# Modulation rows of the gate phases as split products, their parts made by GpSimd

**Profiler page.** How to read it: one execution, slowest core, us unless ns; L and a number is a source line. 1 busy time by engine, 2 the same in 40 slices (tenths; PEclk the granted TensorE clock), 3 DMA queues, 4 the chain that set the end, 5 groups by cost and what they waited for, 6 DMA issues and landing times.

```text
span 2265.1 us, 31519 instructions
## 1 busy us (share of the span) xinstructions
PE 2231.6 (99%) x12816; PEld 2174.0 (96%) x12816; DVE 1374.7 (61%) x2288; ACT 884.2 (39%) x1226; POOL 713.9 (32%) x310
## 2 busy tenths in 40 slices
PE   8999999999999999999999999999999999999998
PEld 4988899999999999999999998999999999999998
DVE  6589855768757656533476687888365244443246
ACT  4587863344111111232353545654443323111134
POOL 3500021542121021332553545542353334121232
PEclk9999999999999999999999999999999999999999
DMA  9323233341433233433343454352343143321323
GB/s 306 120 76 106 96 129 138 127 152 63 134 109 125 94 98 112 132 129 103 112 140 122 150 171 136 130 198 80 124 155 131 56 135 126 112 75 56 102 94 121
DMA packets 211697, 276.12 MB, mean 122 GB/s; under 512 B 4776, under 2 KB 194784, under 8 KB 211040
## 3 DMA queue, kind: packets, MB, share of 16 engines
q1 hardware_dynamic: 183056, 224.36, 30.1%
q10 hardware_dynamic: 26768, 40.30, 5.1%
q0 software_dynamic: 1728, 9.44, 1.0%
HBM read 245.76 MB, written 28.32 MB: 121 GB/s over the span
## 4 chain that ended last, share of the span: by engine, by line
PE 85%; DVE 6%; issue 3%; ACT 2%; POOL 2%; DMA 1%; SPq 0%; ACTq 0%; POOLq 0%; DVEq 0%
PE bank L1042 82%; PE bank L1072 1%; DVE y L2142 1%; PE bank L1097 1%; POOL acc L2682 1%; POOL w_lo L2665 1%; ACT w_hi L1488 1%; DMA mod_stage<-in_l_mod_w 0%; DMA raw<-in_l_ffn_w_out 0%; DVE hid_lo L2465 0%; DVE pool_sum L2551 0%; DVE w_lo L2217 0%; PE bank L1117 0%; DVE y L2127 0%; DVE y L2485 0%
## 5 line engine op out<-in xcount | busy, mean ns | idle before, releaser
L1042 PE MATMUL bank<-mv_hi,w_hi 128*128 128x384 f32 (+2 forms) x2736 | 925.4, 338 | 7.6 <-ACT y L1808 4.1
L1042 PE MATMUL bank<-mv_lo,w_hi 128*128 128x384 f32 (+2 forms) x2736 | 918.4, 336 | 0.0
L1042 PE MATMUL bank<-mv_hi,w_lo 128*128 128x384 f32 (+2 forms) x2736 | 918.2, 336 | 0.0
L2665 POOL TENSOR_TENSOR w_lo<-raw,w_hi 128x2048 fp32r<-128x2048 f32 x106 | 491.4, 4641 | 1167.3 <-ACT w_hi L1488 1099.6
L1042 PEld LDWEIGHTS bank<-mv_hi,w_hi 128*128 128x128 f32 x2736 | 515.2, 188 | 14.0 <-issue 8.7
L1042 PEld LDWEIGHTS bank<-mv_lo,w_hi 128*128 128x128 f32 x2736 | 515.3, 188 | 0.8
L1042 PEld LDWEIGHTS bank<-mv_hi,w_lo 128*128 128x128 f32 x2736 | 515.1, 188 | 0.0
L1488 ACT ACTIVATE w_hi<-raw 128x2048 fp32r<-128x2048 f32 x159 | 299.6, 1908 | 393.1 <-DMA raw<-in_l_ffn_w_out 219.5
L1042 PE MATMUL bank<-hid_hi,w_hi 128*128 128x384 f32 (+2 forms) x1056 | 361.5, 342 | 6.4 <-DVE hid_lo L2465 3.1
L2485 DVE TENSOR_TENSOR y<-y,bank 128x384 f32<-128x384 f32 (+2 forms) x480 | 258.6, 553 | 160.3 <-PE bank L1042 160.3
L1042 PE MATMUL bank<-hid_hi,w_lo 128*128 128x384 f32 (+2 forms) x1056 | 355.7, 337 | 0.0
(11 more groups left out here) (163 smaller groups left out, 1831.5 us busy)
## 6 DMA issues: line engine op xcount, KB each, us to landing
raw<-in_l_ffn_w_in SPq DMA_DIRECT2D x92, 1024.0 KB, 5.1
raw<-in_l_ffn_w_out SPq DMA_DIRECT2D x46, 1024.0 KB, 4.9
raw<-in_l_mod_w SPq DMA_DIRECT2D x42, 1024.0 KB, 5.1
residual<-y ACTq DMA_DIRECT2D x10, 1536.0 KB, 6.9
x_old<-residual ACTq DMA_DIRECT2D x10, 1536.0 KB, 7.0
raw<-in_l_w_in SPq DMA_DIRECT2D x8, 1024.0 KB, 5.5
mod_stage<-in_l_mod_w SPq DMA_DIRECT2D x6, 1024.0 KB, 12.3
raw<-in_l_w_out SPq DMA_DIRECT2D x6, 1024.0 KB, 5.4
```

The costliest lines, as they stand in the source:

```text
L1042: last = pe.matmul(out, w, x, start=start and n == 0, stop=stop and n == len(steps) - 1)
L2665: pool.tensor_tensor(w_lo[:, slot(w), :], raw[:, q % 2, :], w_hi[:, slot(w), :].bitcast(F32), ALU.subtract).then_inc(w_lo_pool, 1)
```

**Old kernel.**

| | us |
|---|---|
| median of 3 runs | 2267.27 |
| lowest, highest | 2267.06, 2269.76 |
| profiled execution, its own time | 2266.86 |
| its span | 2265.1 |
| TensorE busy | 2231.6 (99%) |
| VectorE busy | 1374.7 (61%) |
| ScalarE busy | 884.2 (39%) |
| GpSimd busy | 713.9 (32%) |

**Task.**

```python
def modulation(cond, w, b):
    m = jax.nn.silu(cond) @ w + b                 # cond: c or c_ctx; w: 1024 x 6144
    return jnp.split(m[:, None, :], N_MOD, axis=-1)

def rglru_direction(u, wa, ba, wx, bx, lam, h0, reverse):
    ...
    r = jax.nn.sigmoid(ra + ba.astype(jnp.float32))       # ra, ix: blocks of 256 x 256
    i = jax.nn.sigmoid(ix + bx.astype(jnp.float32))
    log_a = -LRU_C * r * jax.nn.softplus(-lam.astype(jnp.float32))
    a = jnp.exp(log_a)
    b = jnp.sqrt(-jnp.expm1(2.0 * log_a)) * (i * u32)
    a_cum, b_cum = lax.associative_scan(_lin_combine, (a, b), reverse=reverse, axis=1)
    h = a_cum * h0.astype(jnp.float32)[:, None, :] + b_cum
    ...
```

**Change tried.** In the gate phases the row product becomes a split product. GpSimd makes both parts of the modulation granule: it copies it, rounded, into a slot of `w_hi` and subtracts into `w_lo` (`row_split`). The slot is that of the next granule that is not split yet (`ROW_SLOT_OF`, out of `BEHIND_ROW`). cond is split once into `cond_parts`, 128 x 4 per k tile: two high columns, two low ones. TensorE then makes 16 products of 256 columns, and gets four rows. ScalarE copies four rows, and the turn becomes a float32 product with a constant 4 x 2 matrix that adds high and low rows (`C_FOLD`), in front of the second fill instead of behind the last. The granule that shares the slot is split behind the row product: its high part by ScalarE in front of Exp, its low part by VectorE behind the convolution, in pairs 1, 2, 3, 4, 5 and 7. Modulation 14 is loaded one place earlier than branch 1, 15 in front of branch 2.

```diff
-               ("branch", 0): (12, 13), ("gates", 3): (13, 14), ("branch", 1): (14, 15), ("branch", 2): (15, 16),
+               ("branch", 0): (12, 13), ("gates", 3): (13, 15), ("branch", 1): (15, 16),
...
-            units += gate_units(n, j) + [("row", m, 0, 0)] + FILLS[n, j] + [("turn", m, 0, 0)]
+            units += gate_units(n, j) + [("row", m, 0, 0)] + FILLS[n, j][:1] + [("turn", m, 0, 0)] + FILLS[n, j][1:]
...
+BEHIND_ROW = {1: 4, 2: 5, 3: 6, 4: 7, 5: 8, 7: 9}
+ROW_SLOT_OF = [BEHIND_ROW.get(i, BEHIND_ROW.get(i + 1)) for i in range(2 * NLB)]
...
-                        sp.wait_ge(p_freed, UNIT["turn", MOD[before], 0, 0] + 1)
+                        sp.wait_ge(p_ready, UNIT["turn", MOD[before], 0, 0] + 1)
...
                 if kind == "row":
-                    row_product(bank[P_BANK[p]][0:2, 0:2 * P], n).then_inc(p_ready, 1)
+                    pe.wait_ge(row_parts, n - FIRST_MODS + 1)
+                    s = slot(ROW_SLOT_OF[n - FIRST_MODS])
+                    for i in range(2 * KT):
+                        v = slice(i // 2 * 2 * P, (i // 2 + 1) * 2 * P)
+                        last = pe.matmul(bank[P_BANK[p]][0:4, 0:2 * P], cond_parts[:, i // 2, :], (w_hi, w_lo)[i % 2][:, s, v],
+                                         start=i == 0, stop=i == 2 * KT - 1)
+                    last.then_inc(p_ready, 1)
...
-                        last = pe.transpose(bank[P_BANK[p]][:, 2 * c:2 * c + 2], row[:, c * P:(c + 1) * P], const[0:2, 0:2])
+                        last = pe.matmul(bank[P_BANK[p]][:, 2 * c:2 * c + 2], row[:, c * P:(c + 1) * P],
+                                         const[0:4, C_FOLD:C_FOLD + 2], start=True, stop=True)
...
+                evacuate_row(FIRST_MODS + pair)
+                if pair in BEHIND_ROW:
+                    act.wait_ge(p_ready, UNIT["row", FIRST_MODS + pair, 0, 0] + 1)
+                    split_hi(BEHIND_ROW[pair])
                 for d in range(2):
                     col = 8 * d + pair
                     act.activation(lru_a[:, d, :], lru_a[:, d, :], ACT.Exp, scale=neg_rate[:, col:col + 1]
...
-                    for w in NEXT_GRANULES["gates", (2 * n + j - 1) // 2, 1 - j] if s else []:
-                        split_lo(w)
+                    if 2 * n + j in BEHIND_ROW:
+                        split_lo(BEHIND_ROW[2 * n + j])
...
+            def row_split(i):
+
+                q, w = Q["mod", 0, FIRST_MODS + i], ROW_SLOT_OF[i]
+                src = raw[:, q % 2, :]
+                pool.wait_ge(raw_landed[q % 2], LANDED[q])
+                pool.wait_ge(*released(w - 3))
+                if i and ROW_SLOT_OF[i - 1] == w:
+                    pool.wait_ge(p_ready, UNIT["row", FIRST_MODS + i - 1, 0, 0] + 1)
+                link(pool.tensor_copy(w_hi[:, slot(w), :], src))
+                pool.tensor_tensor(w_lo[:, slot(w), :], src, w_hi[:, slot(w), :].bitcast(F32), ALU.subtract
+                                   ).then_inc(row_parts, 1)
...
-            for k in range(KT - 1):
-                store_h(k)
+            link(pool.tensor_copy(cond_parts[:, :, 0:2], cond[:, :, :]))
+            link(pool.tensor_tensor(cond_parts[:, :, 2:4], cond[:, :, :], cond_parts[:, :, 0:2].bitcast(F32), ALU.subtract))
+            for i in range(2 * NLB):
+                row_split(i)
+                if i:
+                    store_h(i - 1)
```

More of the change, by code:

```diff
@@ L60 @@
 EDGES = [(w, w // 2, w // 2 - 1) for w in WINDOWS]
-NC = C_EDGE + sum(a + b for _, a, b in EDGES)
+C_FOLD = C_EDGE + sum(a + b for _, a, b in EDGES)
+NC = C_FOLD + 2
 NPOS = 4 * GRID_H + 4 * GRID_W
@@ L691 @@
 DVE_SPLITS = [*[WEIGHT["w_out", i] for i in range(2, 6)], WEIGHT["gate", 0, 0], WEIGHT["up", 0, 0]]
-ON_DVE = sorted([0, 4, 5, 6, 7, 8, 9, *DVE_SPLITS, *HALVES, *AFTER_POOL, LAST_SPLITS[-1]])
+ON_DVE = sorted([0, *BEHIND_ROW.values(), *DVE_SPLITS, *HALVES, *AFTER_POOL, LAST_SPLITS[-1]])
 ON_POOL = [w for w in range(len(WEIGHT)) if w not in ON_DVE]
@@ L759, in program @@
     cond = place("cond", [P, KT, 2], F32, region(KT * 2 * 4))
+    cond_parts = place("cond_parts", [P, KT, 4], F32R, region(KT * 4 * 4))
     modv = place("modv", [P, 2, 48, 2], F32, region(2 * 96 * 4))
@@ L788, in program @@
         w_hi_ready = sem("w_hi_ready")
+        row_parts = sem("row_parts")
         w_lo_dve, w_lo_pool = sem("w_lo_dve"), sem("w_lo_pool")
@@ L1213, in unit @@
                     pe.wait_ge(p_freed, UNIT["row", n, 0, 0] + 1)
-                    row = raw[0:2, Q["mod", 0, n] % 2, :]
+                    row = raw[0:4, Q["mod", 0, n] % 2, :]
                     for c in range(2):
-                        last = pe.transpose(bank[P_BANK[p]][:, 2 * c:2 * c + 2], row[:, c * P:(c + 1) * P], const[0:2, 0:2])
+                        last = pe.matmul(bank[P_BANK[p]][:, 2 * c:2 * c + 2], row[:, c * P:(c + 1) * P],
+                                         const[0:4, C_FOLD:C_FOLD + 2], start=True, stop=True)
                     last.then_inc(p_ready, 1)
@@ L1633, in evacuate_row @@
                 act.wait_ge(p_ready, p + 1)
-                act.activation(raw[0:2, Q["mod", 0, m] % 2, 0:2 * P], bank[P_BANK[p]][0:2, 0:2 * P], ACT.Copy
+                act.activation(raw[0:4, Q["mod", 0, m] % 2, 0:2 * P], bank[P_BANK[p]][0:4, 0:2 * P], ACT.Copy
                                ).then_inc(p_freed, 1)
@@ L1712, in gates @@
                     u_split_hi(n + 1, 1)
-                evacuate_row(FIRST_MODS + pair)
                 for d in range(2):
@@ L1728, in _ @@
                         evacuate(fill)
-                    take_turn(FIRST_MODS + 2 * n + j)
-                    split_next(("gates", n, j))
+                        if fill == FILLS[n, j][0]:
+                            take_turn(FIRST_MODS + 2 * n + j)
+            split_next(("gates", NLB - 1, 1))
             for n in range(1, 4):
@@ L2697, in _ @@
             split_lo(1)
+            pool.wait_ge(cond_ready, 1)
             pool.wait_ge(lam_inverse, 1)
@@ L2768, in _ @@
             upto(ENDLESS)
-NEXT_GRANULES = {("rec", 0): [], ("rec", 1): [2, 3], ("gates", 0, 0): [4], ("gates", 0, 1): [5], ("gates", 1, 0): [6],
-                 ("gates", 1, 1): [7], ("gates", 2, 0): [8], ("gates", 2, 1): [9], ("gates", 3, 0): [],
-                 ("gates", 3, 1): [10], ("branch", 1): [11], ("branch", 2): [12], ("branch", 3): [13]}
+NEXT_GRANULES = {("rec", 0): [], ("rec", 1): [2, 3], ("gates", 3, 1): [10], ("branch", 1): [11], ("branch", 2): [12], ("branch", 3): [13]}
 WEIGHTS = set(WEIGHT.values())
@@ L2855, in constants @@
         edge += [w / (w - t) for t in range(1, right + 1)]
-    out = np.concatenate([np.eye(P), np.tile(np.array(edge)[None], (P, 1)), emb(GRID_H), emb(GRID_W)], axis=1)
+    fold = (np.arange(P)[:, None] % 2 == np.arange(2)[None]).astype(np.float32)
+    out = np.concatenate([np.eye(P), np.tile(np.array(edge)[None], (P, 1)), fold, emb(GRID_H), emb(GRID_W)], axis=1)
     return np.ascontiguousarray(out.astype(np.float32))
```

**After the run.** Slower: a run takes 1.4% more time than it did.

The changed kernel took 2299.24 us in the median, the kernel before in the same session 2267.16 us: 1.0137 times as long, 95% interval 1.0121 to 1.0153, so 32.1 us slower. The forecast was 2305 us, slower, with a range of 2272 to 2322. The profiled execution of after has a span of 2297.6 us, that of before 2265.1: 32.5 us more.

A forecast was written before the change was run, and what follows sets the result against it. It took VectorE, held by GpSimd, to pace the gate phases: five periods, 127.8 us, plus 5 x 6.9, then ScalarE's loop, put branch 1 at 353.9, 37.8 us later; 2266.86 + 37.8 gave 2305 us, range 2272 to 2322.

The forecast's parts named there:

- Who pays for B: Gate phases: GpSimd's time on the parts is added to VectorE's, which has no room in the first five periods.
- B: GpSimd's time for one row's parts: copy 2.3 us plus subtraction 4.63 us, together 6.9 us a row.
- Row 0 costs nothing: Before the first recurrence step VectorE idles 4.44 us, so the first row's parts cost 0 and the step stays at 129.1.
- the prediction's 127.8: Five periods of VectorE's own work between recurrence steps, 26.6 or 24.0 us each, without GpSimd's blocking.
- 305.6 + 7 x B: The sum for the start of branch 1 in us, with B the blocking a row.
- only part blocks: Rival, gate phases: copy free or GpSimd slips under the scans, B 3.5 to 4.6; 2272 to 2290 us, chance 0.18.
- The loop of the last pairs: Pairs 6 and 7, paced through ScalarE: step 6 to its scans' end 11.1 + 6.9 us, then 15.8 to branch 1.
- The row product is not late: Gate phases: the parts are done before TensorE's row product, which waits for banks ScalarE empties late; no cost.
- The row product: TensorE's 16 products of 256 columns take 1.9 us instead of 3.55; net gain 1.5 us a row, lost in waits.
- GpSimd is starved: Rival: VectorE's bursts hold GpSimd off; beyond 16 us a row each further us costs 7; 2326 at 19, chance 0.07.
- TensorE stays the bound: Rival: VectorE runs beside GpSimd; 7 x 1.5 us gain less 1.9 in the tail is 8.6 us, 2258.7; chance 0.13.
- Nothing new binds later: Behind the start of branch 1, the last scans are covered by two branch granules; no further cost.

The follow-up runs named there:

- e1: The changed kernel, but GpSimd makes the parts of row 0 only; rows 1 to 7 multiply what stands in the slots: 2265.49 us, 0.9985 of the kernel before.
- e5: The changed kernel with each GpSimd rounding copy of the parts made twice: 2312.59 us, 1.0200 of the kernel before.
- e2: The changed kernel's new order, but rows as float32 products of the raw granule and no parts by GpSimd: 2272.20 us, 1.0017 of the kernel before.
- e7: The changed kernel with ScalarE rounding granules, no low part, 8 products a row, turned-row copy before the last square roots: 2263.15 us, 0.9979 of the kernel before.
- e10: e7 without its altered ScalarE order in the last pair: 2266.63 us, 0.9999 of the kernel before.
- e4_loads_ahead: The changed kernel with the loads of modulation 11 and 13 in front of gate granules 2 and 3: 2303.91 us, 1.0155 of the kernel before.
- e3: The changed kernel with GpSimd's rounding copy for every row, but its subtraction for row 0 only: 2272.69 us, 1.0019 of the kernel before.
- e9_fill: The changed kernel with GpSimd's copy and subtraction after the first row replaced by three constant fills of w_hi: 2269.09 us, 1.0007 of the kernel before.

**Why the prediction was right, point by point.**

- **Who pays for B: right.** VectorE's operations on two tiles stood still while GpSimd read. VectorE's busy time grew by 41.6 us, of GpSimd's 8 x (1.90 + 4.62) = 52.2 us. e1 takes the cause away and the loss goes with it; in e5 one more copy of 1.9 us a row costs 1.9, of it 1.6 by held operations.
- **"Row 0 costs nothing": right.** Its parts, made from 111.61 to 118.20 us, hold two products of VectorE (6.31 us for the two at 114.50, 1.36 each before), and the idle time in front of the first step takes that: 2.84 us in place of 4.44. The step starts at 130.00 and not at 129.06, but for another reason. It is released by ScalarE's square root, and e2, e7 and e10, in which GpSimd makes no parts at all, start it later still, at 130.72, 130.42 and 130.40. GpSimd's operation on lam that started at 94.08 us before starts at 94.88, so 0.8 us of the 0.9 were there before any part was made. Where they come from is open.
- **B itself: the term that was too large.** The prediction had 6.9 us a row, of it 2.3 for the copy. The copy took 1.90 us where nothing held it (at 111.61 us); that is 0.4 x 7 = 2.8 us of the sum. The rest is that the two engines don't exclude each other to the full: the five distances from the first step to step 5 add up to 156.1 us, 28.3 over the prediction's 127.8, so B was 5.7 us, 0.9 less than 6.52. Instead of 5 x 6.9 = 34.5 us the distances cost 28.3, and step 5 started at 286.12, not at 291.4. The prediction's own line, 305.6 + 7 x B, gives 345.2 with this B, and 346.1 with the 0.9 us of the later first step; measured 346.49.
- **The number: nearer than its parts.** Branch 1 started 7.4 us earlier than forecast (346.49 for 353.9). The 2.1 us by which the span grew further behind it weren't in the sum and took some of that back, so the time is off by 5.8. For its own mechanism the prediction had 2302 to 2321 us; 2299.24 lies under that and is inside only the wider range. Its 2272 for "only part blocks" doesn't follow from B of 3.5 to 4.6 either, which gives 2281 to 2289.
- **The loop of the last pairs: right.** From the start of step 6 to the end of its scans: forecast 18.0 us, measured 16.8 (313.78 to 330.54), again by B. From there to branch 1: forecast 15.8, measured 15.95.
- **"The row product is not late": wrong, without effect.** Two rows were (12.2 us with a third), because SP's queue held their loads behind gate granules. The prediction looked at ScalarE and the turn but not at what SP has in front of that load. The wait was off the path here (e4_loads_ahead), but in e5, where the parts come later still, it isn't.
- **The row product: right.** 16 products start 0.1145 us apart, 1.83 us at full clock, forecast 1.9. It didn't matter, as forecast: TensorE's gain went into its waits. But it idled only 29.4 us more in all, not 40 to 55, and the longest of the waits were for GpSimd's parts (12.2 us), not for lru_a (6.7).
- **"Only part blocks": fell.** The copy holds VectorE (e3). Its price alone is 1.0 us a row and not 1.9; that part of it falls where TensorE would set the pace anyway, as in e1's second window, is my reading and wasn't tested.
- **"GpSimd is starved": fell.** VectorE held GpSimd off for 2.0 us in one instruction at most (the copy at 201.12 us took 3.91 for 1.90), and for 2.9 in the two of one row.
- **"TensorE stays the bound" at 8.6 us of gain: too large.** e1 is that case and gives 3 us, or 4.1 at the start of branch 1 of its profiled execution. The step that failed is the addition of 7 x 1.5 us of gain as if TensorE set all the pace; the earlier trace rows already showed VectorE at 23.4 of 24.2 us, and in e1 TensorE waits 3.9 us for VectorE's u_lo. Another 1.2 us is the later first step (130.25 for 129.06). With B = 0 the prediction's line was wrong in the other direction as well: e1 has branch 1 at 311.98, 6.4 us behind its 305.6.
- **The line has a bend.** From the changed kernel to e5 a microsecond of GpSimd's reading in each row costs 13.35 / 1.9 = 7.0 us, as the line has it, but only by the late parts; without their 1.9 us it is about 6. From e1 to the changed kernel it is 33.75 / 6.52 = 5.2 on the average.
- **Nothing new binds later: nearly.** 30.4 of 32.5 us were lost in front of branch 1. Most of the rest is the clock (below).

**What to carry to other kernels.**

An idle engine is not a free engine. Before work goes to GpSimd, ask what it reads and what VectorE does at that time: GpSimd's 6.5 us of reading cost VectorE 5.7, so the work costs little only where VectorE idles (row 0) or does something that isn't held. VectorE's copies of 128x384 out of a bank (L2498), at 614.94 us of the changed kernel beside a subtraction of GpSimd, kept their 0.56 us. Here the same subtraction was cheaper on VectorE itself. Where two engines are nearly full, a gain on one is worth only the distance to the other: work the sum out for both in every stage (3 us, not 8.6). And look at the last wait of a stage: moving three instructions on ScalarE was worth 3.5 us there, the eight shorter rows at most about 1.

**What the runs showed of the hardware.**

GpSimd's fills of 128x2048 (1.82 us each) run beside VectorE's scans and products at no cost, its copy (1.90) and subtraction (4.62) of the same size don't.

TensorE's granted clock fell where it had idled, though not after each wait (e1 and e9_fill above). It waited 7.97 us for parts until 210.76 us. The windows around that:

```profile
205.00:217.70 12.70, 6.94 (x30) 5.69 (x31) 12.38 (x10) 6.72 (x6) 6.06 (x3) 0.60 0.12 46
217.70:227.90 10.20, 10.20 (x61) 9.94 (x60) 10.10 (x9) 8.30 (x12) 0.00 (x0) 1.00 0.50 152
```

and in TensorE's order of time the row product behind the wait:

```profile
210.76 0.37 PE L1221 MATMUL bank<-w_hi,cond_parts 128*4 128x256 f32 x1 [7.97 <-POOL w_lo L2749]
...
211.14 0.42 PE L1221 MATMUL bank<-w_hi,cond_parts 128*4 128x256 f32 x1
211.35 0.42 PE L1221 MATMUL bank<-w_lo,cond_parts 128*4 128x256 f32 x1
```

Its products start 0.214 us apart there, against 0.1145 at full clock: the lower level, 1.2 GHz instead of 2.4. Here this costs nothing, as VectorE sets the pace: its next step starts at 224.24 us with no idle time in front. At the end of the stage it does:

```profile
346.50:352.00 5.50, 5.50 (x23) 5.50 (x24) 5.43 (x3) 2.02 (x2) 3.39 (x1) 0.69 0.11 34
352.00:357.70 5.70, 5.70 (x35) 5.70 (x34) 5.63 (x4) 0.99 (x2) 1.20 (x1) 1.00 0.56 182
```

Behind the wait of 4.03 us, the first products of branch 1 are 0.32 us apart, later 0.173: 5.5 us at a mean clock of 0.69 do the work of 3.8, so 1.7 us are lost. That is most of the 2.1 us by which the span grew more than the start of branch 1.
